# Attention's probabilities times values, as two column tiles of 64 instead of zero-padded tiles of 128

**Trace summary.** The page is one execution under the profiler, slowest core; times in us unless marked ns, Lnnn a source line. Parts: engine busy times, 40 slices in busy tenths (PEclk is TensorE's granted clock), DMA queues, the critical chain, the costliest instruction groups (busy, mean ns, idle before and its releaser), DMA issues.

```text
span 309.6 us, 5961 instructions; the slowest of 8 cores (307.5 to 309.6 us)
## 1 busy us (share of the span) xinstructions
PE 299.8 (97%) x2373; PEld 292.6 (95%) x2373; DVE 237.7 (77%) x438; ACT 179.5 (58%) x319; POOL 67.8 (22%) x50
## 2 busy tenths in 40 slices
PE   7799899999998999999999999999999999999996
PEld 6698799899997999999999999999999999999996
DVE  1794878787887975899999999999999984444410
ACT  2894958736465854867567666666666643333310
POOL 2000000000000000564654655655644000000000
PEclk9589999999999999999999999999999999999999
DMA  6988843244264564366456455455465569777400
GB/s 154 341 234 195 180 162 132 74 138 125 98 186 135 157 220 171 101 231 198 151 204 201 151 199 197 159 193 197 160 189 179 159 178 252 216 211 199 130 19 17
DMA packets 16983, 52.61 MB, mean 170 GB/s; under 512 B 1811, under 2 KB 4156, under 8 KB 16956
## 3 DMA queue, kind: packets, MB, share of 16 engines
q1 hardware_dynamic: 16956, 52.23, 55.5%
HBM read 51.16 MB, written 1.06 MB: 169 GB/s over the span
## 4 chain that ended last, share of the span: by engine, by line
PE 90%; DVE 3%; DMA 3%; ACT 2%; issue 1%; SPq 1%; DVEq 0%
PE psum L512 28%; PE psum L514 28%; PE psum L513 27%; DMA w_raw<-w_main 3%; PE psum L641 2%; PE psum L599 1%; PE psum L620 1%; DVE w_lo L410 1%; PE psum L527 1%; DVE scratch L1025 1%; ACT w_hi L737 1%; ACT w_hi L743 0%; DVE scratch L1015 0%; ACT head_rstd L749 0%; DVE u_lo L1117 0%
## 5 line engine op out<-in xcount | busy, mean ns | idle before, releaser
L512 PE MATMUL psum<-u_hi,w_hi 128*128 128x258 f32 (+2 forms) x496 | 146.3, 295 | 3.2 <-DVE u_lo L972 3.1
L514 PE MATMUL psum<-u_hi,w_lo 128*128 128x258 f32 (+2 forms) x496 | 142.4, 287 | 0.0
L513 PE MATMUL psum<-u_lo,w_hi 128*128 128x258 f32 (+2 forms) x496 | 142.0, 286 | 0.0
L737 ACT ACTIVATE w_hi<-w_raw 128x1024 fp32r<-128x1024 f32 (+1 forms) x91 | 93.7, 1034 | 33.2 <-PE psum L514 31.2
L410 POOL TENSOR_TENSOR w_lo<-w_raw,w_hi 128x512 fp32r<-128x512 f32 x40 | 66.0, 1672 | 168.1 <-ACT w_hi L737 168.1
L410 DVE TENSOR_TENSOR w_lo<-w_raw,w_hi 128x1024 fp32r<-128x1024 f32 (+1 forms) x71 | 84.1, 1189 | 21.0 <-ACT w_hi L737 20.8
L512 PEld LDWEIGHTS psum<-u_hi,w_hi 128*128 128x128 f32 x496 | 94.7, 191 | 5.1 <-issue 2.5
L513 PEld LDWEIGHTS psum<-u_lo,w_hi 128*128 128x128 f32 x496 | 95.3, 192 | 0.5
L514 PEld LDWEIGHTS psum<-u_hi,w_lo 128*128 128x128 f32 x496 | 94.9, 191 | 0.0
L512 PE MATMUL psum<-g_hi,w_hi 128*128 128x256 f32 (+1 forms) x240 | 67.6, 282 | 1.3 <-DVE w_lo L410 1.3
L514 PE MATMUL psum<-g_hi,w_lo 128*128 128x256 f32 (+1 forms) x240 | 67.2, 280 | 0.0
(11 more groups left out here) (120 smaller groups left out, 204.2 us busy)
## 6 DMA issues: line engine op xcount, KB each, us to landing
w_raw<-w_main SPq DMA_DIRECT2D x68, 512.0 KB, 3.6
w_raw<-w_down SPq DMA_DIRECT2D x16, 448.0 KB, 4.1
w_raw<-w_down SPq DMA_DIRECT2D x8, 512.0 KB, 4.3
x_gains<-x SPq DMA_DIRECT2D x3, 386.0 KB, 9.1
w_raw<-w_main SPq DMA_DIRECT2D x4, 256.0 KB, 8.1
bias<-bias_rows SPq DMA_DIRECT2D x2, 512.0 KB, 8.0
out<-h SPq DMA_DIRECT2D x8, 128.0 KB, 4.0
x_gains<-x SPq DMA_DIRECT2D x1, 390.0 KB, 5.7
```

Source lines behind the costliest of these rows:

```text
L512: pe.matmul(o, hi, a_hi, start=first, stop=False)
L513: pe.matmul(o, hi, a_lo, start=False, stop=False)
L514: return pe.matmul(o, lo, a_hi, start=False, stop=last)
L737: act.activation(w_hi[:, u % SLOTS, 0:n], w_raw[:, u % RAW_SLOTS, 0:n], ACT.Copy).then_inc(w_hi_done, 1)
```

**Old kernel.**

- median of 3 runs: 311.56 us (311.14 to 312.05)
- the profiled execution: 312.09 us; span 309.6 us on the slowest core, 307.5 us on the fastest
- granted clock of the cores: 0.983 to 1.000
- busy: PE, PEld, DVE, ACT, POOL: 299.8, 292.6, 237.7, 179.5, 67.8 us
- chain that ended last: PE 90%, DVE 3%, DMA 3%, ACT 2%
- L641 in that chain: 2% of the span

**Task.**

```python
# D_MODEL 1024, SEQ 2048, 8 query heads of 64, 2 key/value heads, window 128, D_FF 2816, float32
u = rms_norm(h, norm_mix_g)
proj = einsum('bsd,de->bse', u, w_in)          # conv gates b, c, h; q; k; v
y_conv = gate_b * causal_dwconv(gate_c * hc, conv_w)
q, k = rms_norm(q, q_norm_g), rms_norm(k, k_norm_g)
# blocks of 128 queries against the previous and their own 128 keys
logits = where(valid, einsum('bnqhgd,bnkhd->bnhgqk', qb, kband) * scale + bias, -1e30)
m = maximum(max(logits), sink); p = exp(logits - m)
probs = p / (sum(p) + exp(sink - m))
y_attn = einsum('bnhgqk,bnkhd->bnqhgd', probs, vband)      # the product that the change touches
h = h + einsum('bse,ed->bsd', concat(rms_norm(y_conv), rms_norm(y_attn)), w_out)
u = rms_norm(h, norm_ffn_g)
g, val = split(causal_dwconv(einsum(u, w_up), ffn_conv_w) + ffn_conv_b)
h = h + einsum('bsf,fd->bsd', silu(g) * val, w_down)
```

**Patch.** The values lie without zeros. The matmuls of `e=0` have 64 stationary columns and write partitions 0 to 63 of the bank, those of `e=1` write partitions 64 to 127. The order is changed so that the two halves alternate, and both copies of the probabilities are awaited before the first matmul. GpSimd's zeroing of the values' buffers and the waits for it go.

```diff
-        v32 = over_g(1, "v32", [P, 3, 4, HEAD_DIM])
-        vh32 = over_g(1, "vh32", [P, 2, 4, HEAD_DIM])
+        v32 = over_g(1, "v32", [P, 3, 2, HEAD_DIM])
+        vh32 = over_g(1, "vh32", [P, 2, 2, HEAD_DIM])
...
-            pool.memset(v32[:, :, 1:3, :], 0.0)
-            pool.memset(vh32[:, :, 1:3, :], 0.0).then_inc(zeros_set, 1)
...
                 for e in range(2):
                     pe.wait_ge(probs_copied[e], a + 1)
-                    for b in range(2):
+                for b in range(2):
+                    for e in range(2):
+                        rows = slice(e * HEAD_DIM, (e + 1) * HEAD_DIM)
                         if ATTENTION[a] is None:
-                            o, part = psum[:, STAT_BANK, 0:QT * FFN_HALO], slice(0, HALO_PART)
-                            values = vh32[part, b, 2 * e:2 * e + 2, :].rearrange("p g d -> p (g d)")
+                            o, part = psum[rows, STAT_BANK, 0:QT * FFN_HALO], slice(0, HALO_PART)
+                            values = vh32[part, b, e, :]
                             shares = probs_t[part, e, b * P:(b + 1) * P].rearrange("p (n q) -> p n q", n=QT) \
                                 [:, :, 0:FFN_HALO]
                         else:
-                            o = psum[:, STAT_BANK, 0:2 * P]
-                            values = v32[:, 1 - ATTENTION[a][0] + b, 2 * e:2 * e + 2, :].rearrange("p g d -> p (g d)")
+                            o = psum[rows, STAT_BANK, 0:2 * P]
+                            values = v32[:, 1 - ATTENTION[a][0] + b, e, :]
                             shares = probs_t[:, e, b * 2 * P:(b + 1) * 2 * P]
-                        mm = pe.matmul(o, values, shares, start=(e, b) == (0, 0), stop=(e, b) == (1, 1))
+                        mm = pe.matmul(o, values, shares, start=b == 0, stop=b == 1)
                 mm.then_inc(pv_done, 1)
...
-                act.wait_ge(zeros_set, 1)
-                act.activation(v32[:, :, 0:4:3, :],
+                act.activation(v32[:, :, :, :],
...
-                dve.wait_ge(zeros_set, 1)
-                dve.tensor_copy(vh32[part, :, 0:4:3, :],
+                dve.tensor_copy(vh32[part, :, :, :],
```

More of the change, by code:

```diff
@@ L339, in build_layer @@
         vec_loaded, fixed_loaded = sem("vec_loaded"), sem("fixed_loaded")
-        table_loaded, zeros_set = sem("table_loaded"), sem("zeros_set")
+        table_loaded = sem("table_loaded")
         first_half_loaded = [sem(f"first_half_loaded{u}") for u in range(HALVED)]
```

**Effect.** The edit saved 0.88% of the run time.

The changed kernel takes 308.44 us (median of 4 runs, 308.06 to 308.65), and its ratio to the kernel before is 0.9912, with a 95% interval of 0.9899 to 0.9926. Taken from 311.56 us that is 2.7 us less (311.56 x 0.0088), with 2.3 to 3.1 us as the interval. The median of before in this comparison, 311.81 us, contains one disturbed run, so the ratio and not the difference of the medians is used. The ratio is not simply 308.44 / 311.56, which would give 3.1 us; later the kernel before took 311.26 us (median of 19 runs), 2.8 us more than the changed kernel. The forecast was 309.5 us, with a range of 308.4 to 311.7 us; the median lies at the lower edge of that range.

What follows compares the result with a forecast made beforehand. TensorE was taken to bound the kernel. Four full steps at 0.56 us make 2.2 us, of which 2.0 were kept: 311.56 - 2.0 = 309.5 us, 8 times in 10 between 308.4 and 311.7 us.

Steps and rivals of the forecast that it cites:

- full steps: Probabilities times values in the four full attention steps: each saves 0.56 us (0.66 less perhaps 0.1), 2.2 us for four.
- halo step: The attention step of 0.79 us with passes of 8 columns: between a gain of 0.2 us and a loss of 0.1 us.
- what reaches the end: After VectorE's part of the chain, 86 us to 94 us: 2.0 of the 2.2 us saved are kept.
- TensorE bounds the stretch: In the first phase, the chain of waits consists of TensorE's matmuls from 44 us to 86 us without a gap.
- Column halves overlap as row halves do: Values' passes on two column halves overlap like the scores' on row halves: 1.73 us a full step falls towards 1.07 us.
- The strongest way to the other side: Eight passes still take 1.73 us, and ten drains of the array cost about 0.1 us each: 312.6 us; slower overall 0.08.
- The merged waits and GpSimd's zeroing: Before the first matmul, awaiting both probability copies costs nothing; the zeros no longer written at the start were off the path.

**Why the prediction was right, and where it was too small.**

The forecast was 309.5 us, 2.1 us faster. The main cause of the measured 2.7 us: on the two column halves of TensorE's array two matmul passes run at once. In each of the four full attention steps the eight passes of probabilities times values took 1.73 us with 128 zero-padded columns and take 1.01 us with 64 columns on two halves. With the same 64 columns and the same order, but everything put into one half (the other half of the result left out), they took 1.87 us, and the kernel 312.14 us (ratio to the kernel before 1.0026) instead of 308.44 us. The mechanism was forecast, but each of its three terms, full steps, halo step and what reaches the end, came out too small; that 308.44 us still lies within the stated range of 308.4 to 311.7 us, by 0.04 us, is luck.

- **TensorE bounds the stretch: right.** The chain of waits ran over its matmuls without a gap up to VectorE's operation at 86.21 us, which now stands at 82.51 us.
- **Column halves overlap as row halves do: right.** It was inferred from the scores, which use the two row halves and took 1.07 us for as many passes. The column halves took 1.01 us. Half of 1.73 us is 0.87 us, and dividing the array costs 0.14 us a step (1.87 against 1.73 us in the kernel with one half), which makes 1.01 us: the passes overlap whole. The Trainium skill, TensorEngine Tiling (Array Packing), section Key Properties, says that different tiles can load weights and multiply in parallel; the overlap in this trace, 1.01 against 1.87 us, agrees.
- **0.56 us for each full step, 2.2 us for four: a little too small.** From the scores' time, 0.66 us a step, 0.1 us was taken off for entering and leaving the divided array. But the scores' 1.07 us hold the entering already, since they too follow an undivided matmul and are 0.20 us longer than the 0.87 us of full overlap. The pieces got shorter by 0.72 us each. Leaving costs 0.20 us more where an undivided matmul follows (0.32 instead of 0.12 us), which is so behind two of the four steps; the two others are followed by scores, which divide the array themselves. That makes 4 x 0.72 - 2 x 0.20 = 2.48 us. The same page and section of the Trainium skill says that a change of the tiling mode drains TensorE. The 0.20 us on leaving agree with that rule.
- **The halo step (two tokens' products) between a gain of 0.2 and a loss of 0.1 us: too small.** It fell from 0.79 to 0.34 us, and gives back 0.10 us in the next pass: 0.35 us gained. Its passes stream only 8 columns, so the weight loads weigh more. With 64 columns, but all of them in one half, it took 0.56 us; the second half then brought the other 0.22 us. The forecast knew that weight loads set this step and did not draw the conclusion that half the columns make them shorter (137 instead of 192 ns).
- **Only 2.0 of 2.2 us reach the end: wrong.** The doubt was that VectorE, which carries the chain from 86 to 94 us, could not take up the whole; the forecast added up four of its idle times, 1.21, 0.38, 0.53 and 0.58 us, as its reserve there. The first two stand at 77.83 and 78.70 us, ahead of that part. And its part there took 8.16 us after as it took 8.15 us before, and simply began earlier, because VectorE was waiting for TensorE when that part began: 0.53 us before, 0.24 us after. The 0.53 us are less than the gain; it was still waiting because its own work ahead of that point had moved up too, by all but 0.29 us of the gain. The idle times inside that part were no reserve that had to be spent, and TensorE's wait behind it stayed at 1.26 us. All of 2.48 + 0.35 = 2.83 us arrived, against 2.0 us that were forecast.
- **The strongest way to the other side, halves that don't overlap and 312.6 us (ten changes of the array's division at 0.1 us): did not come, but it was well priced.** The kernel with all the products in one half is that case. It took 312.14 us, 0.8 us more than the kernel before by the ratio; entering and leaving cost 1.06 us there (4 x 0.14 + 2 x 0.20 + 0.10), and the shorter halo step took 0.23 us off.
- **The merged waits and GpSimd's zeroing cost or bring nothing: right.** The order and the merged waits alone, on the padded values, gave 311.39 us and a ratio of 0.9999 (0.9984 to 1.0014). The zeroing was not changed alone; the kernel with everything in one half did without it too and was 0.81 us slower (0.4 to 1.2), where its TensorE pieces say 0.83 us.

**What to carry to other kernels.**

A matmul whose stationary operand is padded with zeros to 128 columns, so that two results can lie in one bank, is work for two column halves: without the padding each half computes its own, and eight passes of 256 columns went from 1.73 to 1.01 us. What it brings is read from another place in the same trace where the array is divided already, and the price is 0.14 us on entering (within the 1.01 us) and 0.20 us of the next undivided matmul. The steps that were followed by other divided matmuls gave nothing back behind them, so it is worth trying to put divided stages next to each other. Whether a gain ahead of a stretch that another engine bounds survives depends on whether that engine is still waiting at the entry of the stretch afterwards (0.24 us here), not on its idle time within it; its idle time at the entry before the change, 0.53 us, was less than the 2.84 us that arrived.

**What the runs showed of the hardware that was not expected.**

- The two halves need not alternate. With both matmuls of the lower half issued ahead of both of the upper half a step took 1.02 us, and the kernel 308.39 us (ratio to the kernel before 0.9901, 0.9885 to 0.9918). Two passes were under way within 0.05 us of the start of a step, whereas with everything in one half only one was, so TensorE began work for the idle half ahead of earlier work for the busy one. The upper half's first pass stood behind the lower half's four; how much farther TensorE can reach wasn't tried. The Trainium skill, TensorE: Matmul & The Clock Gate, section The mechanism, says that a weight load for another group of rows of the array is pulled ahead of matmuls in flight, while matmuls start and end in program order; here passes for another group of columns, not only their loads, started ahead of earlier ones, and the measurement decides.
- Dividing the array and using one half costs 0.14 us in a full step and 0.20 us in the undivided matmul behind it; a step of tiny matmuls is shorter in one half all the same (0.56 against 0.79 us), which fits its smaller weight loads (138 against 192 ns).
- On leaving the divided array the next weight load starts late: the loads stood still for 0.39 us ahead of it, with two halves and with one, and for no time in the kernel before. What TensorE waits for in that time the trace doesn't show.
